# Forgetting attention of a decoder step: eight sample windows in a loop, against transposed key pages and strip products for all samples together

**Profiler page.** One profiled execution on the slowest core, in us unless ns is written; L12 is line 12 of the kernel. 1 busy time (PEld: TensorE's weight loads), 2 busy tenths in 40 slices (PEclk: granted clock), 3 DMA queues, 4 the chain that ended last, 5 costly groups with the idle time before them and its releaser, 6 DMA issues.

```text
span 1539.6 us, 19139 instructions
## 1 busy us (share of the span) xinstructions
PE 1382.9 (90%) x6334; PEld 754.0 (49%) x6346; DVE 644.8 (42%) x1699; ACT 247.8 (16%) x518; POOL 103.4 (7%) x198
## 2 busy tenths in 40 slices
PE   6999966999989999999899879988989889999995
PEld 4887543687854343344577523332325544343343
DVE  2232444310053535344300377778771253444444
ACT  2002223410022000000200111222120131000001
POOL 3330211100000000000000001111110000000000
PEclk8899998999989999999899856679679989999997
DMA  9864855757495999999943346677653639999991
GB/s 372 311 230 151 273 181 201 249 192 301 140 380 215 400 399 404 398 394 417 403 145 134 126 159 220 219 246 277 214 193 118 271 125 394 399 410 398 396 419 82
DMA packets 74347, 421.73 MB, mean 274 GB/s; under 512 B 9225, under 2 KB 10521, under 8 KB 35745
## 3 DMA queue, kind: packets, MB, share of 16 engines
q1 hardware_dynamic: 52704, 347.72, 57.9%
q0 software_dynamic: 20512, 67.65, 12.8%
q10 hardware_dynamic: 1056, 5.36, 0.9%
HBM read 398.55 MB, written 22.14 MB: 273 GB/s over the span
## 4 chain that ended last, share of the span: by engine, by line
PE 78%; DVE 10%; DMA 6%; issue 3%; ACT 2%; DVEq 1%; SPq 0%; POOLq 0%; ACTq 0%
PE bank L795 75%; DMA ring<-wstream 6%; PE bank L851 1%; DVE arena L2190 1%; DVE arena L2026 1%; DVE h L2186 1%; DVE x L2042 1%; DVEq L2021 1%; ACT arena L1543 1%; ACT xn L1426 1%; DVE arena L2055 1%; DVE arena L1740 1%; PE bank L809 0%; DMA x<-x_in 0%; PE bank L1342 0%
## 5 line engine op out<-in xcount | busy, mean ns | idle before, releaser
L795 PE MATMUL bank<-arena 128*128 128x264 f32 (+7 forms) x1200 | 409.6, 522 | 46.3 <-DVE x L2042 20.1
L795 PE MATMUL bank<-ring,arena 128*64 128x512 f32 (+3 forms) x1856 | 390.6, 558 | 13.6 <-issue 5.8
L795 PEld LDWEIGHTS bank<-arena 128*128 128x128 f32 (+3 forms) x1200 | 172.1, 170 | 261.1 <-issue 193.1
L795 PEld LDWEIGHTS bank<-ring,arena 128*64 128x64 f32 (+3 forms) x1856 | 141.0, 137 | 245.7 <-issue 206.7
L1408 ACT ACTIVATE arena<-bank 128x256 f32<-128x256 f32 (+6 forms) x186 | 87.1, 472 | 567.7 <-PE bank L795 468.0
L795 PE MATMUL bank<-h,ring 128*128 128x264 f32 x640 | 147.0, 391 | 0.0
L795 PEld LDWEIGHTS bank<-h,ring 128*128 128x128 f32 x640 | 122.9, 193 | 22.7 <-issue 1.3
L795 PE MATMUL bank<-arena,ring 128*128 128x264 f32 x512 | 117.6, 393 | 2.5 <-DMA ring<-wstream 1.7
L2042 DVE SCALAR_TENSOR_TENSOR x<-bank,mod,x 128x256 f32<-128x256 f32 x256 | 119.1, 472 | 0.0
L795 PEld LDWEIGHTS bank<-arena,ring 128*128 128x128 f32 x512 | 99.1, 194 | 20.4 <-issue 2.2
L795 PE MATMUL bank<-arena,cst 16*128 16x128 f32 (+9 forms) x242 | 83.3, 502 | 28.6 <-DVE arena L2251 19.7
(11 more groups left out here) (242 smaller groups left out, 905.9 us busy)
## 6 DMA issues: line engine op xcount, KB each, us to landing
ring<-wstream SPq DMA_DIRECT2D x296, 1024.0 KB, 8.7
arena<-vcache POOLq DMA_DIRECT2D x64, 512.0 KB, 5.5
arena<-kcache SPq DMA_DIRECT2D x64, 512.0 KB, 4.7
arena<-state POOLq DMA_DIRECT2D x28, 512.0 KB, 4.5
ss_out<-arena POOLq DMA_DIRECT2D x28, 512.0 KB, 3.9
xn<-state POOLq DMA_DIRECT2D x4, 512.0 KB, 4.9
ss_out<-xn POOLq DMA_DIRECT2D x4, 512.0 KB, 6.2
sp_out<-arena ACTq DMA_DIRECT2D x4, 512.0 KB, 2.7
```

The costliest lines, as they stand in the source:

```text
L795: ins = nc.tensor.matmul(out, w, rhs, start=start, stop=stop, skip_group_check=True)
```

**Old kernel.**

| | us |
|---|---|
| median of 3 runs | 1534.19 (1531.38 to 1535.48) |
| the profiled execution | 1541.3 |
| its span, first to last instruction | 1539.6 |
| TensorE busy, matmul | 1382.9 (90%) |
| VectorE busy | 644.8 (42%) |
| ScalarE busy | 247.8 (16%) |
| read from and written to HBM | 421.7 MB |

**Computes.**

```python
past_k = cache_k[page_table].reshape(nb, past_len, FOX_HEADS, FOX_HD)   # 8 samples x 8 pages, 16 heads of 64
past_v = cache_v[page_table].reshape(nb, past_len, FOX_HEADS, FOX_HD)
past_lf = cache_logf[page_table].reshape(nb, past_len, FOX_HEADS)

logf = log_sigmoid(n @ w_f + b_f);  F = cumsum(concat([past_lf, logf]), axis=1)
s = einsum('bqhd,bkhd->bhqk', q, k) * FOX_HD ** -0.5
s = s + Fq[..., :, None] - Fk[..., None, :]
s = where(k_pos <= q_pos, s, NEG_INF)
o = einsum('bhqk,bkhd->bqhd', softmax(s), v)
x = x + g1 * (o.reshape(B, L, 1024) @ w_fo)
```

**Patch.** The attention layer is written anew. Nothing before it changes but the order in which three small tables are laid out, and nothing behind it.

- **Pages.** The host lays the key cache out transposed (page, 128 features, tile, 128 rows). One ring of eight pages serves keys, then values. POOL loads all 128 pages, eight before the layer, the others in two loops; SP loads none and its stream runs through. The page table is given twice: in the order of use of the keys (pairs of pages, all samples) and sample by sample.
- **Order.** Queries come first, each slot followed by one m1b slot; the gate; then four groups of key pages before each of the eight key and value slots.
- **Scores.** `qz_of` holds for each sample and tile 32 columns of weights: zero but for the sample's four columns in its strip. A group is two pages of one sample: eight products, four strips, 256 wide, all samples adding up in one bank of 128 rows (a row is a head of a sample). The decay is added by products of `past_F` with the identity; the own key has its own eight products. There is one maximum, one exponential and one sum for all samples.
- **Values.** The probabilities are transposed once (`pastT`). A value page takes four products, one per strip, 32 columns by 256; the rows of other samples in a strip's result are not used. `sample_turn` picks the four rows of the sample by columns of the identity.
- **Heads.** The eight windows are unrolled. Head scores read `fq`, `fk` and `Fsb` in place, the decay with a broadcast column of `negeye` as weights, so the staging copies and `negF` are gone. The scores of the next pair stand between value pages 5 and 7.

```diff
--- before.py
+++ after.py
-S_M1B = S_KVM + 8
-S_KV = S_M1B + 4
-S_FQ = S_KV + 8
-S_FO = S_FQ + 4
+S_FQ = S_KVM + 8
+S_M1B = S_FQ + 1
+S_KV = S_FQ + 8
+S_FO = S_KV + 8
...
-            stream(S_RET + 2, S_MOE0 + 3 * NE)
...
-            for j in range(4):
-                key_page(0, j, True)
-
-            stream(S_KVM, S_FO + 5)
...
-            with sp.Fori(0, NS - 1) as it:
-                for j in range(NPG):
-                    key_page(it + 1, j)
-            stream(S_FO + 5, SLOTS)
+            stream(S_RET + 2, SLOTS)
...
-            for j in range(4):
-                load_page(vpg, vcache, v_in, j, page_of(j))
+            for r in range(PAGES):
+                load_page(kcache, r, page_of(r))
...
+            with pool.Fori(0, NPAGES // PAGES - 1) as lap:
+                for r in range(PAGES):
+                    page_id = page_of(lap * PAGES + (PAGES + r))
+                    pool.wait_ge(page_used, lap * (PAGES // 2) + (r // 2 + 1))
+                    load_page(kcache, r, page_id)
+
+            for r in range(PAGES):
+                page_id = page_of(NPAGES + r)
+                pool.wait_ge(page_used, NPAGES // 2 - PAGES // 2 + r // 2 + 1)
+                load_page(vcache, r, page_id)
+            with pool.Fori(0, NPAGES // PAGES - 1) as lap:
+                for r in range(PAGES):
+                    page_id = page_of(lap * PAGES + (NPAGES + PAGES + r))
+                    pool.wait_ge(page_used, lap * PAGES + (NPAGES // 2 + r + 1))
+                    load_page(vcache, r, page_id)
...
+            def key_pages(n):
...
+                keys = page[:, r:r + 2, :].rearrange("p e (t n) -> p t e n", t=KT)
+                for half in range(2):
+                    for s in range(MG):
+                        t = 2 * s + half
+                        mm(ps[strip(s), cols], qz_of[:, b, t, :], keys[:, t, :, :], b + half == 0, False,
+                           page_used if half and s == MG - 1 else None)
...
+            pe.wait_ge(queries_ready, 1)
+            for i in range(8):
+                for n in range(4 * i, 4 * i + 4):
+                    key_pages(n)
                 take_slot(S_KV + i)
...
+            def value_page(b, g):
+                m = NPG * b + g
...
+                for s in range(MG):
+                    mm(ps[strip(s), 0:256], pT_past[:, g, strip(s)], page[:, m % PAGES, 256 * s:256 * s + 256],
+                       g == 0, False, page_used if s == MG - 1 else None)
...
+            for b in range(NS):
+                value_page(b, 0)
+                value_page(b, 1)
+                head_turn(b, 0)
+                value_page(b, 2)
+                head_turn(b, 1)
+                value_page(b, 3)
+                head_values(b, 0)
+                value_page(b, 4)
+                head_values(b, 1)
+                value_page(b, 5)
+                if b + 1 < NS:
+                    head_scores(b + 1, 0)
+                value_page(b, 6)
+                if b + 1 < NS:
+                    head_scores(b + 1, 1)
+                value_page(b, 7)
+                own_value(b)
+                if b:
+                    sample_turn(b - 1)
+            sample_turn(NS - 1)
...
-            modulate(h, coef2, G_MIX1, mod[1], SH1, SC1)
+
+            half = [slice(64 * r, 64 * r + 64) for r in range(2)]
+            step(nc.vector.memset(qz_cols, 0.0))
+            step(nc.vector.memset(qa, 0.0))
...
-        "kcache": a["cache_k"].reshape(pool, PAGE, D),
+        "kcache": a["cache_k"].reshape(pool, PAGE, KT, P).transpose(0, 3, 2, 1).reshape(pool, P, D),
```

More of the change, by code:

```diff
@@ L112, in add @@
     def add(self, key, bank):
-        self.at[key] = (bank, self.count[bank], 0)
+        self.at[key] = (bank, self.count[bank])
         self.count[bank] += 1
-    def loop(self, steps, jobs):
-        first = list(self.count)
-        per = [sum(b == bank for _, b in jobs) for bank in range(8)]
-        for key, bank in jobs:
-            self.at[key] = (bank, self.count[bank], per[bank])
-            self.count[bank] += 1
-        self.count = [f + steps * n for f, n in zip(first, per)]
 L = [0, 1, 2, 3]
@@ L598, in slot, with result @@
             return ring[:, n % R, :].rearrange("p (k c) -> p k c", k=rows)
[L600 to L606 removed]
+        def result(eng, key):
+            b, n = at[key]
             eng.wait_ge(filled[b], n + 1)
@@ new lines, in _, with own_scores @@
+            scores_ps = [None]
+            def own_scores():
+                pe.wait_ge(diag_ready, 1)
+                for m in range(2):
+                    moved(pe, ("fk", 3, m))
+                ps, full = begin("own")
+                for half in range(2):
+                    for s in range(MG):
+                        t = 2 * s + half
+                        mm(ps[strip(s), 0:NS], qa[:, t, :], fk[:, t, TP:T], half == 0, False)
+                mm(ps[:, 0:NS], past_tot[0:1, :], c_("minus", 1), False, False)
+                mm(ps[:, 0:NS], lf_diag, c_("minus", FH), False, True, full)
@@ L2273, in _ @@
-            window("first", 0)
-            with dve.Fori(0, NS - 2) as it:
-                own_steps.enter(it, 18)
-                window("mid", it + 1, it)
-                own_steps.leave(NS - 2)
-            window("end", NS - 1)
-            window("last", NS)
-            residual("fout", mod[1][:, 8 * GT1:8 * GT1 + 8, :])
+                nc.vector.tensor_copy(v_sam[:, i * 256:(i + 1) * 256], ps[0:NS, 0:256]).then_inc(free(("fvs", i)), 1)
+            sample_values(0)
+            ps = result(dve, "own")
```

766 lines of the change are left out of this document (307 added, 459 removed).

**After the run.** Run time went down by 8.6%.

The changed kernel takes 1402.42 us (median of 4 runs, 1396.41 to 1408.36) against 1534.1 for the kernel before (1531.38 to 1535.48). The ratio is 0.9144, with a 95% interval from 0.9101 to 0.9186. The forecast was 1365, in a range from 1347 to 1415. Ratios leave out executions that are over 1.5% above the fastest of their kernel, which concerns two executions of the kernel with the late first pages alone. The profiled execution took 1408.36 us, its span 1406.5. Against the 1541.3 of the profile before this is 133 us less, where the sum said 169. So the gain is real and large, and 36 us of what was promised are missing. The page of the changed kernel shows two things at once.

A forecast was written before the change was run, and what follows sets the result against it. It blamed narrow products, a half-time low clock and a dependent tail per pass. Stages plus 6 us of charges put output projection at 1007.3 against 1176.4, 169 less: 1372 from the profile, 1365 by the median; range 1347 to 1415.

The forecast's parts named there:

- the sum: Attention layer's stages and two charges added up: output projection starts at 1007.3 against 1176.4, 169 us less.
- the forecast's own case: Whole kernel: a time of 1356 to 1378 us, given 65 in 100.
- mild forms of the rivals: Whole kernel: weaker versions of slow POOL and low clock, included in the range 1347 to 1415.
- That rival, and its sign: Page products: strips run one after another, +159 us to 1524, or slower than before at 1746 at low clock; 2 in 100.
- the step that failed: Value pages: each sample's TensorE work runs at full clock, 11.7 us per sample.
- the rival of a low clock: Value stage: clock stays at the 1.2 GHz level, 85 to 90 us more, 1452; 6 in 100.
- The work of a pass: Value stage: pages, own value, scores, transposes, output products and turning take 11.7 us of TensorE per sample.
- the rival of costly changes: Value and key stages: each change of shape costs 0.15 us, 14 and some 4 us more, 1383; 12 in 100.
- POOL set the pace of the values: Value stage: issues 1.52 us apart, 12.2 per eight pages, give 92 us; TensorE alone would take 89.4.
- the rival of a slower POOL: Key and value stages: 2.2 us per page adds 31 us to keys and 38 to values, 1434; 7 in 100.
- The waits for pages after each burst: Key stage: the eight-page ring refills late after bursts, a page landing 5.5 us after issue; 6.7 us of waits.
- The charge of the first mixture layer: Head of first mixture layer: POOL loads eight pages instead of four, delaying a weight slot; 0 to 5 us, 3 taken.

The follow-up runs named there:

- the best version: Changed kernel with padded decay, late first pages, spread key pages and the `k_out` store moved behind the last columns: 1360.14 us, 0.8855 of the kernel before.

**Why the prediction was right and wrong.**

**The gain itself: right.** The time is within the range, though not within the forecast's own case (1356 to 1378): it lies in the part that was kept for mild forms of the rivals. VectorE's products with key pages are gone, and nothing took their place. The narrow value products were worth some 80 us, shown by putting them back. The strips do run side by side with pages as moving operand: eight of them take 1.07 us at the full clock, as a modulation step did. That rival, and its sign, fell.

**The value stage: the step that failed is the full clock.** The sum had each sample "at full clock", and the rival of a low clock had 6 in 100, because "strips fill the array, and the gap that stood before each low stretch is gone". The gap is indeed gone, and the columns are filled. Neither kept the clock up here. What moved it is how many of the 128 rows the products use: with the decay padded the stage is 94.6 us (forecast 94), with the strips on half of their rows 136.8, with narrow but full-height products the clock stays at 0.98. It is rows, not the part of the array at work: a 16-column product of 128 rows fills an eighth of it, the halved strips a half, and the first has the higher clock. The old profile did not exclude this: I read the low stretches as the work of 16-column products and of the gap, and did not ask which other products stood there. The groups by form of the old kernel, 866 to 1176.4, had them:

```profile
L795 PE MATMUL bank<-arena,cst 8*128 8x512 f32 x36 | 20.5, 693 | 1.9 <-DVE arena L2158 1.9
L795 PE MATMUL bank<-arena 64*128 64x256 f32 x32 | 17.4, 641 | 0.0
L795 PE MATMUL bank<-arena,cst 16*128 16x256 f32 x32 | 17.4, 638 | 0.0
```

Even the rows of six records that I took for six of a value page (0.72 us each against 0.45) hold four of them and two of a score with 64 rows; the same six take 2.31 at the full clock. The Trainium skill (TensorE: Matmul & The Clock Gate, Part 1: The HAM clock gate) explains the clock by how busy the engine is, and this case does not agree if one reads busy as the profile does: 117.81 busy of 118.60 us, at 0.77. Of the rival's 85 to 90 us, 24 came about in the profile and 18 in the second one. It was its mild form, of which the range held a part and the sum nothing. Since passes of the same work ran at either level, in the old kernel (37.9 and 32.0 us) as with the halved strips, the rows tell in which direction the clock goes, not when it falls.

**The work of a pass: nearly right.** At the full clock a pass is 12.24 us against 11.7. If all of the difference went to the 14 changes of shape, each would cost 0.04 us, not 0.15. So the rival of costly changes fell, and so did its 14 us. About 0.24 of the difference is the turning of the output, 0.54 us where 0.3 stood. The rule of the Trainium skill (TensorEngine Tiling (Array Packing), Key Properties) that a change of mode drains the engine may hold; by this sum its price here is no more than some 0.04 us.

**POOL: its pace was mis-sized.** I took 1.52 us from one issue to the next and let POOL set the pace of the values at 12.2 us a pass. The timeline of POOL in the changed kernel, keys and then values, has less:

```profile
795.23 0.53 POOL L661 DMA_DIRECT2D arena<-kcache  x1 [0.82 <-PE bank L729]
796.49 0.53 POOL L661 DMA_DIRECT2D arena<-kcache  x1 [0.73 <-issue]
797.82 0.53 POOL L661 DMA_DIRECT2D arena<-kcache  x1 [0.80 <-issue]
...
821.97 0.53 POOL L661 DMA_DIRECT2D arena<-kcache  x1 [8.11 <-PE bank L729]
...
1010.98 0.53 POOL L661 DMA_DIRECT2D arena<-vcache  x1 [0.82 <-issue]
1012.32 0.53 POOL L661 DMA_DIRECT2D arena<-vcache  x1 [0.81 <-issue]
```

It issues 1.26 to 1.34 us apart, and waits 8.11 us for a free page in between. The row before had 0.99 us put down to a wait on TensorE within its 1.52; I took the spacing of a waiting queue for its pace. At 1.34 us eight issues are 10.7 us, against a pass of 12.24, and TensorE waits for no value page. So POOL does not set the pace of the values, and the rival of a slower POOL fell. The bound is not far off, though: in the kernel without decay, where TensorE does wait for pages, POOL's 56 issues are 1.47 us apart in the mean (918.9 to 999.75), 11.8 us for eight. Whether the issues or the transfers set that pace was not tried.

That the stage at the full clock takes 94.6 us, against 94 in the sum, is therefore luck. TensorE's own work was forecast at 89.4 and 2 of tail, 3.2 too little, and a bound that does not hold added 2.6.

**The key stage: right mechanism, wrong size.** The waits for pages after each burst were foreseen, at 6.7 us in all; they were 14.0. A key page lands in 7.8 us, not in the 5.5 of a value page of the old kernel; a value page of the changed kernel lands in 5.2, in a stage with 249 GB/s in place of 332. The timeline of TensorE shows at what pace they come:

```profile
804.47 1.07 PE L729 MATMUL bank<-arena 128*32 128x256 f32 x16 [1.47 <-DMA arena<-kcache]
807.00 1.07 PE L729 MATMUL bank<-arena 128*32 128x256 f32 x16 [1.45 <-DMA arena<-kcache]
809.46 1.93 PE L729 MATMUL bank<-arena 128*32 128x256 f32 x16 [1.39 <-DMA arena<-kcache]
```

```profile
801.90:811.00 9.10, 4.79 (x66) 2.09 (x65) 0.19 (x1) 0.30 (x1) 3.44 (x7) 0.89 1.03 420
```

The second fence is the stretch of the same waits. A pair comes every 2.5 us. That is as fast as all DMA engines move pages at 420 GB/s (two pages of 0.52 MB in 2.5 us), and it is also POOL's own pace for two issues (795.23 to 797.82 above); which of the two sets it is not told apart. The working took the landing time from a less loaded stretch into a loaded one. Seen from the start of the burst at 790.4, the last page was issued after 11.3 us (801.65, against 11.7 in the working) and TensorE could go on after 19.1, not 17.2. Beside the waits the clock falls (the last step above takes 1.93). The stage took 16.6 us more than in the best version, 127.0 against 110.4; 11.2 of these are waits, so the clock, 0.93 against 1.00, is left with 5.4. I had taken 3 for it. Without these, the count of the work holds: 107.6 busy in the best version, against 108.8.

**The charge of the first mixture layer: not shown in its size.** The head went from 33.2 to 36.7 us, 3.5 against the 3 taken, but another profile of the old kernel, which loads four pages there, has 36.5. The wait for a weight slot went from 1.2 to 2.5 us, which is the part that the pages account for. The stage behind, too, began at 736.8 in the first profile and at 733.2 in the second of the same kernel, so the 3.2 us of the table are within what differs from one execution to the next.

**Modulation rows and queries:** 1.5 us late each. In the first, the reduction at its head took 5.49 us in place of 3.80, at a low clock; in the profile with the spread key pages it took 3.80, and the stage 13.4 us against the 13.7 of the sum. In the second, the sum counted 0.5 us for turning the rows of m1b, once at the end; the timeline has three such groups, at 768.63, 777.39 and 786.16, which cost 0.5, 0.5 and 1.1 us at a full clock.

What stays open: why the untouched part behind the layer took 361 to 370 us from one kernel to another, 4 to 6 of them in the profile with the padded decay; when the clock falls, with the same work at either level; and the total of the late first pages alone.

**What to carry to other kernels.**

Before a clock is forecast, list the weights' rows of the products in a stretch, not only how busy the engine is: a few 16-row products among dense work went with a low clock, and padding them with zeros to 128 rows cost no time and took 18 to 24 us off the stage (some 11 off the whole, by medians). A transfer's landing time holds for the load under which it was read; when bursts of loads meet a full weight stream, divide bytes by the measured rate, and spread the bursts. Compare a row over several profiles before a charge of 3 us is called right. And read an engine's pace from issues between which it waits for nothing.

**What the runs showed of the hardware.**

- A TensorE that is busy for over 99% of a stretch can be held at the 1.2 GHz level for nearly half of it (118.6 us, clock 0.77). Halving the rows that products use, with the same instructions, took the clock from 1.00 to 0.65 and the stage from 94.6 to 136.8 us. Products of 16 columns and 128 rows left it at 0.98.
- Order counts as well: the same few-row products, spread between value pages, gave 0.90 in place of 0.77 and 0.82. And the same work stood at either level within one stage (with halved strips 1.00 for 35 us, then 0.53).
- One store of 1.1 MB in the midst of saturated loads went with a single wait of 5.2 us for a page; without it the longest wait was 1.1.
